# RWKV scan: another order of VectorE's, ScalarE's and TensorE's work within a chunk

**Trace summary.** How to read it: one execution, slowest core, us unless ns; L and a number is a source line. 1 busy time by engine, 2 the same in 40 slices (tenths; PEclk the granted TensorE clock), 3 DMA queues, 4 the chain that set the end, 5 groups by cost and what they waited for, 6 DMA issues and landing times. The chain is left out here.

```text
span 2629.2 us, 42514 instructions
## 1 busy us (share of the span) xinstructions
PE 2472.8 (94%) x17850; PEld 1286.6 (49%) x17850; DVE 978.1 (37%) x1787; ACT 640.2 (24%) x1156; POOL 440.7 (17%) x455
## 2 busy tenths in 40 slices
PE   6999997888888988999999989998999799999998
PEld 3344444777776554433344344443945443334443
DVE  7335434677775343111111134215834611111114
ACT  4443001565664221000000121311633100000000
POOL 0022521244343001000001003111011100100000
PEclk8999999999999999999999999999999899999999
DMA  3334335232332527999999861261551689999997
GB/s 129 144 128 152 108 120 164 71 107 79 79 108 70 219 92 297 399 427 421 417 428 426 343 234 60 100 192 64 164 183 56 262 330 424 426 417 426 427 428 290
DMA packets 216552, 618.83 MB, mean 235 GB/s; under 512 B 40193, under 2 KB 157058, under 8 KB 189746
## 3 DMA queue, kind: packets, MB, share of 16 engines
q1 hardware_dynamic: 188946, 534.69, 52.9%
q10 hardware_dynamic: 14288, 48.25, 4.6%
q0 software_dynamic: 13136, 33.25, 3.2%
HBM read 540.96 MB, written 89.66 MB: 240 GB/s over the span
## 5 line engine op out<-in xcount | busy, mean ns | idle before, releaser
L2584 PE MATMUL moe_psum<-trunk_late,moe_x_t 128*64 128x512 f32 (+2 forms) x912 | 344.2, 594 | 0.9 <-DVE moe_x_t L2711 0.9
L2543 DVE TENSOR_TENSOR moe_buffers_both<-moe_buffers_both,moe_psum 128x512 f32<-128x512 f32 x46 | 49.9, 1085 | 625.1 <-ACT moe_buffers_both L2757 625.1
L2584 PE MATMUL moe_psum<-trunk_early,moe_x_t 128*64 128x512 f32 (+2 forms) x512 | 215.0, 601 | 2.5 <-ACT moe_x_t L2055 2.5
L2584 PEld LDWEIGHTS moe_psum<-trunk_late,moe_x_t 128*64 128x64 f32 (+2 forms) x912 | 121.7, 151 | 162.1 <-issue 160.9
L2599 POOL DMA_INDIRECT expert_rows<-moe_buffers_out,moe_scatter_row x45 | 45.6, 1014 | 870.0 <-DVE moe_buffers_out L2723 861.6
L2584 PE MATMUL moe_psum<-trunk_mixed,moe_x_t 128*64 128x512 f32 (+2 forms) x448 | 181.9, 594 | 0.0
L2757 ACT ACTIVATE moe_buffers_both<-moe_psum 128x512 f32<-128x512 f32 x46 | 27.5, 597 | 611.9 <-PE moe_psum L2584 611.9
L1897 PE MATMUL moe_psum<-trunk_late,trunk_mixed 128*128 128x512 f32 x384 | 170.0, 596 | 0.0
L2584 PE MATMUL moe_psum<-trunk_kept,moe_x_t 128*128 128x512 f32 (+2 forms) x368 | 147.9, 593 | 0.9 <-DVE moe_x_t L2711 0.9
L2584 PE MATMUL moe_psum<-trunk_late,moe_buffers_act_t 128*64 128x512 f32 (+2 forms) x304 | 134.2, 595 | 0.0
L1438 ACT ACTIVATE scan_x<-scan_psum 64x256 f32<-64x256 f32 x320 | 121.0, 378 | 40.8 <-PE scan_psum L1512 27.2
(11 more groups left out here) (522 smaller groups left out, 4435.5 us busy)
## 6 DMA issues: line engine op xcount, KB each, us to landing
trunk_late<-in_moe_w_in SPq DMA_DIRECT2D x49, 2048.0 KB, 20.7
trunk_early<-in_moe_w_in SPq DMA_DIRECT2D x28, 2048.0 KB, 21.2
trunk_mixed<-in_moe_w_in SPq DMA_DIRECT2D x22, 2048.0 KB, 22.7
trunk_kept<-in_moe_w_in SPq DMA_DIRECT2D x19, 2048.0 KB, 23.5
trunk_mixed<-in_moe_w_out SPq DMA_DIRECT2D x18, 2048.0 KB, 24.7
trunk_early<-in_moe_w_out SPq DMA_DIRECT2D x18, 2048.0 KB, 25.5
trunk_late<-in_moe_w_out SPq DMA_DIRECT2D x15, 2048.0 KB, 22.8
trunk_ninth<-in_moe_w_out SPq DMA_DIRECT2D x10, 2048.0 KB, 23.8
```

Source lines behind the costliest of these rows:

```text
L2543: return v.tensor_mul(self.act[:].rearrange("p (k q) -> p k q", k=FF // P), self.silu[:].rearrange(by_row, k=FF // P), self.value_p.rearra ...
L2584: mm = t.matmul(psum[rows, bank + a, :], left[:, k0 + k, rows], weights.units[unit.slot][:, k, a * HALF:(a + 1) * HALF], start=(part != "h ...
```

**Timings so far.**

| | before |
|---|---|
| median of 3 runs | 2631.67 us (2630.4 to 2631.94) |
| profiled execution, its own time | 2630.97 us |
| its span in the profile | 2629.2 us, mean granted clock 0.98 |
| PE busy | 2472.8 us (94%) |
| DVE busy | 978.1 us (37%) |
| ACT busy | 640.2 us (24%) |
| POOL busy | 440.7 us (17%) |
| scan: first and last `grown` | 470.0 and 815.0 us |
| waits in 445 to 850 us: DVE `grown` for PE | 52.1 us in 15 |
| the same: ACT copy of turned keys for PE | 29.7 us in 15 |
| the same: PE first squares for that copy | 11.7 us in 15 |

**Computes.**

```python
def step(S, inp):
    r_t, w_t, k_t, v_t, kk_t, a_t = inp
    sa = jnp.einsum('bhvk,bhk->bhv', S, -kk_t)
    S = (S * w_t[:, :, None, :] + sa[..., None] * (kk_t * a_t)[:, :, None, :]
         + v_t[..., None] * k_t[:, :, None, :])
    return S, jnp.einsum('bhvk,bhk->bhv', S, r_t)
...
_, y = lax.scan(step, S0, (tm(r_h), tm(w_h), tm(k_h), tm(v_h), tm(kk), tm(a_h)))
mean = jnp.mean(y, axis=-1, keepdims=True)
var = jnp.mean(jnp.square(y - mean), axis=-1, keepdims=True)
y = (y - mean) * lax.rsqrt(var + RW_GN_EPS) * ln_w + ln_b
y = y + jnp.sum(r_h * k_h * r_k, axis=-1, keepdims=True) * v_h
y = y.reshape(B, T, D) * gate
```

**Modification.** On VectorE the scaling of the state leaves the end of a chunk and becomes `keep_state`, run in the next chunk behind the first XT copies, with a progress counter of its own, `kept`. The work for the next chunk or trip (`risen`, `add_up`) and the bonus move from between the levels to behind the copies of U; `add_up` goes from the odd chunk to the even one. On ScalarE the exponential `rise` goes from behind level 3 to behind level 2, `fall` from behind level 4 to behind the copies of W, the root of the norm from behind level 3 to behind the copies of W, and `twice` to behind the copies of U. TensorE turns the keys before it makes the decayed products. No instruction is added or removed.

```diff
--- before.py
+++ after.py
@@ -1139,7 +1139,7 @@
         def halves(*steps):
             return [f"{step}.{h}" for step in steps for h in range(2)]
 
-        pe_steps = ["X0.0", "X0.1", "KB.0", "KB.1", "rows"]
+        pe_steps = ["X0.0", "X0.1", "rows", "KB.0", "KB.1"]
         for j in range(LEVELS):
             pe_steps += [f"X{j + 1}.0", f"XP{j}.0", f"X{j + 1}.1", f"XP{j}.1"]
         pe_steps += ["W.0"] + halves(f"XP{LEVELS}") + ["W.1"] + halves("U") + ["Y"] + halves("S")
@@ -1147,8 +1147,9 @@
         dve_steps = ["X0.0", "X0.1", "KB.0", "KB.1", "P0.0", "XT1.0", "XT1.1"]
         for j in range(1, LEVELS - 1):
             dve_steps += [f"XT{j + 1}.0", f"P{j}.0", f"XT{j + 1}.1", f"P{j}.1"]
-        dve_steps += halves(f"P{LEVELS - 1}", f"P{LEVELS}", "U") + ["grown.0", "S.0", "grown.1", "S.1"]
+        dve_steps += halves(f"P{LEVELS - 1}", f"P{LEVELS}", "U", "grown")
         dve = s.progress("dve", dve_steps, credit=2)
+        kept = s.progress("kept", halves("S"), credit=2)
         act = s.progress("act", halves("rows", *[f"X{j}" for j in range(1, LEVELS + 1)], "W", "U") + ["Y"], credit=2)
         mask = s.progress("mask", halves("R"), credit=2)
         squared, summed, logged, rooted, united, shifted = (
@@ -1289,6 +1290,7 @@
             prep.open(v)
             v.sem_inc(prep.sem, 2)
             dve.open(v)
+            kept.open(v)
             mask.open(v)
 
             def add_up(trip):
@@ -1345,9 +1347,17 @@
                     masked(h, 1).then_inc(mask.sem, 1)
 
             def keep_ends(trip):
-                v.wait_ge(dve.sem, dve.after("S.1", trip * 2 - 1))
+                v.wait_ge(kept.sem, kept.after("S.1", trip * 2 - 1))
                 v.wait_ge(a_trip.sem, a_trip.after("fall", trip))
                 v.tensor_copy(ends[:], fall[:, :, :, CHUNK]).then_inc(v_ends.sem, 1)
+
+            def keep_state(chunk):
+                for h in range(2):
+                    v.wait_ge(dve.sem, dve.after(f"grown.{h}", chunk))
+                    if h == 0:
+                        v.wait_ge(v_ends.sem, v_ends.after("ends", chunk // 2))
+                    v.tensor_tensor(state[:, half[h], :], grown[:, half[h], :],
+                                    spread(ends[:, half[h], chunk % 2], 2, HEAD), ALU.mult).then_inc(kept.sem, 1)
 
             def body(trip, last):
 
@@ -1364,22 +1374,25 @@
                                 v.tensor_add(xp[(j + 1) % 2][:, half[h], 1, :], xp[j % 2][:, half[h], 1, :],
                                              wide(XP_BANK + h)[:, :, CHUNK:P]).then_inc(dve.sem, 1)
                         if j == 0:
+                            if chunk:
+                                keep_state(chunk - 1)
                             read_masks(chunk)
                             if b == 0:
                                 keep_ends(trip)
-
-                        if b == 0 or not last:
-                            next_trip, next_b = (trip, 1) if b == 0 else (trip + 1, 0)
-                            if j == 1 and b == 1:
-                                add_up(next_trip)
-                            if j == 4:
-                                risen(next_trip, next_b, "K")
-                                risen(next_trip, next_b, "B")
-                        if j == 3 and b == 1:
-                            bonus(trip)
                     for h in range(2):
                         v.wait_ge(pe.sem, pe.after(f"U.{h}", chunk))
                         v.tensor_copy(vu[b][other[0], 0, half[h], :], slim(XP_BANK + h)[other[0]]).then_inc(dve.sem, 1)
+                    if b == 0:
+                        risen(trip, 1, "K")
+                        risen(trip, 1, "B")
+                        if not last:
+                            add_up(trip + 1)
+                    elif not last:
+                        risen(trip + 1, 0, "K")
+                        bonus(trip)
+                        risen(trip + 1, 0, "B")
+                    else:
+                        bonus(trip)
                     if chunk == 0:
                         v.wait_ge(ready, 1)
                     if chunk == CHUNKS - 1:
@@ -1387,11 +1400,6 @@
                     for h in range(2):
                         v.wait_ge(pe.sem, pe.after(f"S.{h}", chunk))
                         v.tensor_add(grown[:, half[h], :], state[:, half[h], :], slim(kb_bank(h, 1))).then_inc(dve.sem, 1)
-                        v.wait_ge(dve.sem, dve.after(f"grown.{h}", chunk))
-                        if h == 0:
-                            v.wait_ge(v_ends.sem, v_ends.after("ends", trip))
-                        v.tensor_tensor(state[:, half[h], :], grown[:, half[h], :],
-                                        spread(ends[:, half[h], b], 2, HEAD), ALU.mult).then_inc(dve.sem, 1)
 
             all_trips(v, body)
 
@@ -1441,20 +1449,22 @@
                             a.wait_ge(summed, trip)
                             for h in range(2):
                                 gn.log(a, c, sum_banks, h).then_inc(logged, 1)
-                        if b == 0 and trip and j == 3:
-                            a.wait_ge(logged, 2 * trip)
-                            gn.root(a).then_inc(rooted, 1)
-                        if b == 1 and not last and j in (3, 4):
-                            decays(trip + 1, ("rise", "fall")[j - 3])
+                        if b == 1 and not last and j == 2:
+                            decays(trip + 1, "rise")
                     for h in range(2):
                         a.wait_ge(pe.sem, pe.after(f"W.{h}", chunk))
                         a.activation(w_st[:, half[h], :], slim(kb_bank(h)), ACT.Copy, scale=-1.0).then_inc(act.sem, 1)
-                        if h == 0 and (b == 0 or not last):
-                            twice(chunk + 1, 1 - b)
+                    if b == 1 and not last:
+                        decays(trip + 1, "fall")
+                    if b == 0 and trip:
+                        a.wait_ge(logged, 2 * trip)
+                        gn.root(a).then_inc(rooted, 1)
                     for h in range(2):
                         a.wait_ge(pe.sem, pe.after(f"U.{h}", chunk))
                         a.activation(vu[b][other[1], 1, half[h], :], slim(XP_BANK + h)[other[1]],
                                      ACT.Copy).then_inc(act.sem, 1)
+                    if b == 0 or not last:
+                        twice(chunk + 1, 1 - b)
                     a.wait_ge(pe.sem, pe.after("Y", chunk))
                     a.activation(y[:, :, ds(chunk * CHUNK, CHUNK)].rearrange("p (g a) t -> p g a t", a=4), read_out,
                                  ACT.Copy).then_inc(act.sem, 1)
@@ -1562,10 +1572,10 @@
                     for h in range(2):
                         each_head(slim(X_BANK + h), half[h], a_b, kbk[b][:, :, 1, :], source=own)
                     t.wait_ge(doubled, chunk + 1)
+                    turned(kbk[b])
                     for h in range(2):
                         t.wait_ge(dve.sem, dve.after(f"grown.{h}", chunk - 1))
                         decayed_products(h, kbk[b], ar_b)
-                    turned(kbk[b])
                     for j in range(LEVELS):
                         old, new = j % 2, (j + 1) % 2
                         for h in range(2):
@@ -1590,7 +1600,7 @@
                             t.wait_ge(mask.sem, mask.after("R.1", chunk))
                             t.wait_ge(rk_made, trip + 1)
                             gn.bonus_sums(t, rk_ones, rk, sum_banks).then_inc(bonus_summed, 1)
-                    t.wait_ge(dve.sem, dve.after("S.1", chunk - 1))
+                    t.wait_ge(kept.sem, kept.after("S.1", chunk - 1))
                     t.wait_ge(mask.sem, mask.after("R.1", chunk))
                     t.wait_ge(v_in[b], 32 * trip + 32)
                     if chunk == 0:
```

**Estimate beforehand.** In the scan no engine is full, so hand-overs between PE, ACT and DVE bound it. Gains of 3.4 less losses of 2.85 give 0.5 us per pair, about 3 to 4 us over eight pairs: 2628.5 us, range 2616 to 2638.

**Effect.** The edit cost 0.69% of the run time.

| | before | after |
|---|---|---|
| median | 2631.09 us (2630.4 to 2631.94, 4 runs) | 2647.71 us (2645.53 to 2653.61, 4 runs) |
| ratio to before | | 1.0069, 95% interval 1.0056 to 1.0082 |
| span of the profiled execution | 2629.2 us, clock 0.98 | 2643.8 us, clock 0.98 |
| first `grown` (end of chunk 0), last `grown` | 470.0, 815.0 us | 465.1, 829.2 us |

The changed kernel is slower: the ratio of the runs is 1.0069, and the medians lie 16.6 us apart. The profiled span is 14.6 us longer, and the scan accounts for it: chunk 0 ends 4.9 us earlier, and the steady chunks behind it take 19 us more.

A forecast was written before the change was run, and what follows sets the result against it.

The forecast's parts named there:

- The gain between the levels: Scan, between ACT's copies of the powers: moving exponentials, root and DVE's next-chunk work away returns 3.4 us per chunk pair.
- strongest counter-case: Levels of the scan: exponentials partly hidden by PE's work, only 2 of 3.4 us return, DVE's queue costs fully; about 2639 us.
- The products in front of the masks: Level 1, DVE: two state products of 0.42 us each ahead of the read masks cost 0.8 less 0.5 slack per chunk.
- The turned keys: Level 1: decayed products start 0.66 us later behind the turned keys, so DVE's masks wait, in each chunk.
- The root's result: ACT, late root between the copies of W and U: only its push on the second U copy was counted as a cost.
- U: Copies of U on ACT: root and one exponential ahead push them by 0.55 us, in the odd chunk about 0.4.
- The early turn buys nothing: Start of level 1: turning the keys before the decayed products gains nothing, since DVE becomes last.

**Why the prediction was wrong.**

The prediction was 2628.5 us, a small gain, with 2616 to 2638 us as its range. The kernel went from 2631.09 to 2647.71 us. **The main cause is that the two products that scale the state, once a filler at the chunk's end, now stand in front of the read masks, for which TensorE's sums at level 1 wait, and run there beside GpSimd's instructions.** With that step put back alone the kernel took 2633.74 us, some 13.5 us less than the changed one (an estimate, good to some 3 us); put back on top of the root it brought 17.1 us, and moved alone in the kernel before it cost 23.9 us.

The chunks named below are 9 and 10, an odd and an even one; times are for such a pair unless said otherwise.

- **The gain between the levels, over-counted by 2.0 us: the largest miss in the sum.** The exponentials and VectorE's filler out of the levels were taken as 3.4 us, at full length. From the sums to the first U copy, the odd chunk went from 12.67 to 11.71 us and the even one from 11.06 to 10.59: 1.4 us. The prediction's strongest counter-case had this step, ScalarE's instructions partly hidden behind TensorE's own work; it gave 2639 us, the right direction, and kept the prices of the products and of the root.
- **The products in front of the masks, under-counted by 1.4 us.** The prediction saw this queue and priced it at 0.95 us in each chunk: 0.66 for the decayed products that start later behind the turned keys, and 0.8 for the two products less 0.5 of slack, so about 0.6 us in a pair for the products. Measured, level 1 takes longer up to its sums by 1.34 us in the even chunk and 0.68 in the odd one, 2.0 us. The products were priced at 0.42 us each, which they took with GpSimd idle. In the new place GpSimd works from SBUF too, and the two take 1.28 us in odd and 1.88 us in even chunks, 2.64 us in even chunks when moved alone. A duration was carried from one place to another without asking what ran beside it.
- **The turned keys, over-counted by 1.1 us.** The 0.66 us in each chunk came as 0.23 in the even one, and in the odd one the root's effect covers it. The sum for level 1 (1.9 forecast, 2.3 measured without the root's effect) is near only because this error and the one before nearly cancel: luck.
- **The root's result, put at nothing: 1.1 us.** The prediction counted the late root as a gain between the levels and a small push on the U copy. It did not follow the result: the unit on GpSimd waits for it, then ran beside VectorE's moved work and took 5.67 us for 2.79, and ScalarE's affine pieces, which wait for the unit, came to stand in front of the copies of the turned keys. In the odd chunk the first squares began 1.12 us later. With the root put back alone the kernel took 2639.92 us, some 7.3 us less, which is not clear of the noise; with the scaling put back as well the root's old place brought 10.9 us, which is. This is the second cause.
- **U, right in size.** From the first U copy to the read of Y, 0.72 us more in the odd chunk and 0.34 in the even one, 1.06 us where 0.95 was forecast. The split was forecast the other way round, 0.4 and 0.55.
- **"The early turn buys nothing" is not borne out.** Level 1 starts 0.23 us later with it in even chunks, but with the turn put back alone the kernel took 2657.02 us, some 10 us more than the changed one. A part is timing against GpSimd: the products of the state took 2.63 us instead of 1.88. Another part is the granted clock, which fell in three chunks behind the first in that trace and in none of the changed kernel's, and a part lies in chunk 0. How much the order itself is worth stays open.
- **The sum.** Forecast were 0.6 for the products, 1.3 for the turned keys and 0.95 at U against 3.4, so 0.5 us won. Measured were 2.0 for the products, 0.2 for the turned keys, 1.1 for the root's result and 1.06 at U against 1.4, so 3.0 us lost. The 14 chunks behind the first took 19.9 us more, 2.8 for a pair; up to chunk 1 the kernel gained 5.3, most of it through the granted clock (last section), which no step of the prediction concerned.

With state and root both put back, the rest of the change takes 2622.82 us, 6.2 us below before. In the traces chunks 1 to 14 are only 1.4 us shorter. So filling the idle time behind U did no harm; that it gives 6 us isn't shown.

**What to carry to other kernels.**

A filler instruction is only free where nobody waits behind it: before moving it, look in its new place for the next instruction in the same queue that another engine waits for, and put the filler behind that one (behind the masks instead of ahead, 10 us). Price it by what the neighbours do there: two VectorE products with both inputs in SBUF took 0.42 us each alone and 0.55 to 1.40 us beside GpSimd, in most places 0.94 or more. And follow the result of a moved instruction to the end of its chain (root, unit, affine), since a late result makes the last link stand in front of someone else's urgent work. When two traces are compared chunk by chunk, read the granted clock of each chunk first: in the kernel with the scaling put back, a fall of the clock made the sums 1.5 us later, as much as the change of order did.

**What the runs showed of the hardware.**

- VectorE and GpSimd slow each other when both work on two inputs from SBUF; where streams of such instructions met, both lost. GpSimd's four pieces went from 2.79 to 5.67 us and VectorE's two key products from 1.29 to 2.19 us; the running sum beside them from 2.28 to 2.81 us. VectorE's masks, with one input in PSUM, kept their 0.69 us. The Trainium skill says in "SBUF — State Buffer", section "Who interferes with whom", that a VectorE instruction with two SBUF inputs contends with a GpSimd one that reads SBUF, and that the issue order decides who blocks. The trace agrees with the first, and its rows are in line with the second. In the kernel with the state alone moved the first product began at 708.45 us, 0.16 us behind a GpSimd multiplication, and took 1.32 us instead of 0.42, while that multiplication kept the 1.19 us that it takes undisturbed. In the kernel after, the first product began at 705.43 us, 0.35 us ahead of the same multiplication, and took 0.55 us, and the multiplication took 1.25.
- TensorE's granted clock falls in single stretches, and that moves the time by several us beside what the order does. The busy times from chunk 0's first matmul to chunk 1's, in the kernel before, in the kernel after, and in the kernel before with the state alone moved, whose order in chunk 0 is that of before up to the chunk's end:

```profile
435.02:470.40 35.38, 26.45 (x625) 24.38 (x625) 14.95 (x32) 12.10 (x29) 6.79 (x9) 0.75 0.60 193
```

```profile
434.10:465.06 30.96, 23.40 (x625) 21.46 (x625) 15.68 (x32) 12.22 (x29) 6.81 (x9) 0.85 0.70 220
```

```profile
434.33:466.26 31.93, 23.59 (x624) 21.72 (x624) 14.73 (x32) 12.10 (x29) 6.82 (x9) 0.83 0.68 213
```

  The mean granted clock was 0.75, 0.85 and 0.83. The same matmuls kept TensorE busy for 26.45, 23.40 and 23.59 us; the sixteen of the read took 1.12 us before, at 0.50 (the level of 1.2 GHz), and 0.68 us in the other two, at 1.00 (2.4 GHz). So 3.1 of the 4.4 us by which chunk 0 is shorter after the change are faster matmuls, and the third kernel has nearly all of them without the change's order. TensorE had stood idle in chunk 0 of each, with no release that the trace shows: 3.0 and 3.1 us before, 1.1 and 4.0 us after, 2.3 and 2.9 us in the third. What decides how long the lower level lasts stays open.
